# Splitting by thirds of the tokens in the mixing stage, and w_o in eight pieces in the output stage

**Profiler page.** The page is one execution under the profiler, slowest core; times in us unless marked ns, Lnnn a source line. Parts: engine busy times, 40 slices in busy tenths (PEclk is TensorE's granted clock), DMA queues, the critical chain, the costliest instruction groups (busy, mean ns, idle before and its releaser), DMA issues. The chain is left out here.

```text
span 1835.3 us, 26264 instructions
## 1 busy us (share of the span) xinstructions
PE 1483.1 (81%) x8937; PEld 1104.1 (60%) x8953; DVE 1085.2 (59%) x2196; ACT 682.4 (37%) x1338; POOL 315.4 (17%) x265
## 2 busy tenths in 40 slices
PE   3998776979979868887589999879970799999930
PEld 1886324868767734555479999834440577677710
DVE  2542754898888946676652322244542677777748
ACT  2211544464455324444241001111210566666634
POOL 0110772222222100000300000014323111010031
PEclk8998557999989969899779999989985899999975
DMA  8220336566555564512711010242106478972244
GB/s 341 62 79 12 98 131 224 178 223 211 196 181 199 172 225 167 143 44 40 295 55 64 31 63 31 74 188 80 46 26 207 141 280 321 365 297 102 83 164 171
DMA packets 81010, 275.81 MB, mean 150 GB/s; under 512 B 14365, under 2 KB 48608, under 8 KB 70160
## 3 DMA queue, kind: packets, MB, share of 16 engines
q1 hardware_dynamic: 63752, 175.92, 27.5%
q0 software_dynamic: 12416, 81.83, 13.0%
q10 hardware_dynamic: 4752, 16.91, 2.3%
HBM read 238.24 MB, written 80.37 MB: 174 GB/s over the span
## 5 line engine op out<-in xcount | busy, mean ns | idle before, releaser
L1176 DVE TENSOR_SCALAR_CACHE_REDUCE hits<-scores,search_ints 128x384 bf16<-128x384 f32 (+2 forms) x192 | 171.2, 941 | 1.8 <-DVE search_ints L1172 0.6
L2675 DVE TENSOR_TENSOR w_moe_rest<-w_moe,w_moe_high 128x1024 fp32r<-128x1024 f32 x128 | 151.5, 1220 | 20.5 <-ACT w_moe_high L2603 17.3
L2109 PE MATMUL ps<-w_o,mix 128*128 128x512 f32 x288 | 131.0, 616 | 18.9 <-DMA w_o<-w_o 18.9
L123 PE MATMUL ps<-h_high,w_mix_high 128*128 128x344 f32 x384 | 126.1, 328 | 19.2 <-DVE h_t_rest L2004 19.2
L2603 ACT CAST w_moe_high<-w_moe 128x1024 fp32r x128 | 131.4, 1046 | 15.3 <-PE ps L125 10.5
L124 PE MATMUL ps<-w_b_rest,hb_high 128*128 128x512 f32 (+1 forms) x384 | 130.9, 341 | 0.0
L124 PE MATMUL ps<-h_t_rest,w_mix_high 128*128 128x344 f32 x384 | 124.4, 324 | 0.0
L125 PE MATMUL ps<-h_high,w_mix_rest 128*128 128x344 f32 x384 | 124.2, 323 | 0.0
L2018 DVE TENSOR_TENSOR prod<-sig,ps 128x688 f32<-128x688 f32 x24 | 20.9, 871 | 170.8 <-ACT sig L1987 170.8
L2568 PE MATMUL ps<-w_moe,moe_hid_t 128*128 x256 | 115.1, 592 | 1.3 <-ACT moe_y L2622 1.3
L2109 PEld LDWEIGHTS ps<-w_o,mix 128*128 128x128 f32 x288 | 56.2, 197 | 88.4 <-issue 69.1
(11 more groups left out here) (444 smaller groups left out, 3572.7 us busy)
## 6 DMA issues: line engine op xcount, KB each, us to landing
w_moe<-w_moe SPq DMA_DIRECT2D x16, 2048.0 KB, 9.2
win_s<-win POOLq DMA_DIRECT2D x16, 1279.4 KB, 6.6
w_ada_late<-w_ada_late SPq DMA_DIRECT2D x16, 1024.0 KB, 5.0
w_moe<-w_moe SPq DMA_DIRECT2D x16, 1024.0 KB, 10.5
slot_rows<-moe_y ACTq DMA_DIRECT2D x32, 512.0 KB, 8.2
w_mix<-w_mix SPq DMA_DIRECT2D x10, 1408.0 KB, 5.9
xb<-x_tiles SPq DMA_DIRECT2D x24, 512.0 KB, 5.3
win_s<-win POOLq DMA_DIRECT2D x8, 1535.2 KB, 7.0
```

What stands on the lines that cost most here:

```text
L123: nc.tensor.matmul(out, w_high, x_high, start=start, stop=False)
L1176: ch.do(dve.tensor_scalar(hits[j % 2][:, 0:w], k.scores[:, k.score_off[j]:k.score_off[j] + w], level[:, j:j + 1].bitcast(F32), 0.0, ALU.is ...
L2109: last = nc.tensor.matmul(bank(k, 2 * u + c), mix[u][:, kk, :], w_o[:, kk, c * 512:(c + 1) * 512], start=kk == 0, stop=kk == KD - 1)
L2675: dve.tensor_tensor(w_lo[:, c, :], w[:, bass.ds(at + c * UW, UW)], w_hi[:, c, :].bitcast(F32), ALU.subtract)\
```

**Old kernel.**

| what | before |
|---|---|
| time, median of 3 runs (lowest to highest) | 1845.66 us (1841.85 to 1846.47) |
| the profiled execution: its own time / its span | 1837.1 / 1835.3 us |
| TensorE busy, share of the span | 1483.1 us, 81% |
| mixing stage, first DMA issue / first matmul | at 905.0 / 917.2 us |
| the eight loads of `h_t`, 512 KB each: issued | 905.4 to 909.0 us |
| the same, issue to landing, shortest / median / longest | 7.0 / 9.7 / 12.3 us |
| cast of one `h_high` tile (128x1032), ScalarE | 1.05 us |
| cast / subtraction of a whole slab (128x2816), VectorE | 1.62 / 3.09 us |
| sigmoid, product, sum of a column group | 0.75, 0.87, 0.52 us |
| the loop's first reload, which follows the first slab's last matmul | at 966.3 us |
| TensorE from 1000 to 1180 us: busy / matmuls / granted clock | 180.0 us / 1146 / 1.00 |
| TensorE from 918 to 933 us: busy / matmuls / granted clock | 8.99 us / 24 / 0.50 |
| TensorE from 1204 to 1240 us: busy / granted clock | 36.0 us / 0.95 |
| VectorE's wait for the output stage's last small load (`b_r`) | 21.7 us, up to about 1213.3 us |

**Reference program.**

```python
h = x * (1.0 + sc1) + sh1
# ga, gb: the last two column blocks of h @ w_in, 1024 columns each
mixed = (jax.nn.sigmoid(ga) * (ya @ w_up_a) + jax.nn.sigmoid(gb) * (yb @ w_up_b)) @ w_o
x = layer_norm(ALPHA * x + (1.0 + g1) * mixed, ln1_g, ln1_b)
h = x * (1.0 + sc2) + sh2
```

**Change tried.** In the mixing stage ScalarE scales and casts `h`, `ya` and `yb` one third of the columns after the other, and VectorE forms the rests in the same order. The first slab is split in two parts: the high part of its first 8 tiles on ScalarE, the rest of these on VectorE, and the other 14 tiles on VectorE after the fifth rest of `h`; later slabs too have a semaphore for each part. TensorE waits for `h`, `ya` and `yb` by thirds. The loop's loads of the first two slabs after the last are gone, and VectorE's last turn stands outside its loop. In the output stage `w_o` comes in eight DMAs of 512 KB with a semaphore each, and the first tile's product goes piece by piece into both of its banks.

```diff
@@ -1896,6 +1896,7 @@
     nc, sb, ins = k.nc, k.sb, k.ins
     CH = 3
     W = (T + NS) // CH
+    FIRST = KD
     retire(k)
     sb.off = k.mark_sparse
     h_t = sb("h_t", [P, KD, T + NS])
@@ -1916,7 +1917,7 @@
 
     S = k.semaphore
     x_loaded, w_loaded = [S(f"xn_loaded{kk}") for kk in range(KD)], [S("w_mix_loaded0"), S("w_mix_loaded1")]
-    high_ready = S("mix_high_ready")
+    high_ready, first_high, w_first = S("mix_high_ready"), S("mix_first_high"), S("w_mix_first_split")
     samples_ready = S("h_mix_samples_ready")
     h_raw, h_ready, y_split, w_split = S("h_mix_raw"), S("h_mix_ready"), S("ya_yb_split"), S("w_mix_split")
     mm_done, sig_done, taken = S("mix_products"), S("sigmoids_done"), S("mix_taken")
@@ -1937,20 +1938,19 @@
                 sp.dma_start(h_t[:, kk, 0:T], ins["xn_t"][:, kk, :]).then_inc(x_loaded[kk], 16)
             load(1, 1)
             clear_old(k, sp)
-            with sp.Fori(0, KD // 2) as i:
+            with sp.Fori(0, KD // 2 - 1) as i:
                 for u in range(2):
-
-                    src = sp.snap((2 * i + u + 2) % KD)
+                    src = sp.snap(2 * i + u + 2)
                     sp.wait_ge(mm_done, CH * (2 * i + u) + CH)
                     load(u, src)
             for u in range(2):
-                sp.wait_ge(w_loaded[u], 16 * (KD // 2 + 1))
+                sp.wait_ge(w_loaded[u], 16 * (KD // 2))
 
         @block.tensor
         def _(pe):
             with pe.Fori(0, KD // 2) as i:
                 for u in range(2):
-                    pe.wait_ge(w_split, 2 * i + u + 1)
+                    pe.wait_ge(w_first, 2 * i + u + 1)
                     for c in range(CH):
                         m = u * CH + c
                         pe.wait_ge(taken, i * (2 * CH) + m + 1)
@@ -1958,27 +1958,34 @@
                         out = banks(m)
                         sides = ((0, 8, h_hi, h_lo), (8, 8, h_hi, h_lo), (16, 4, ya_hi, ya_lo), (20, 2, yb_hi, yb_lo))
                         for b, (first, tiles, hi, lo) in enumerate(sides):
+                            if b == 1 and c == 0:
+                                pe.wait_ge(w_split, 2 * i + u + 1)
                             if b == 2:
-                                pe.wait_ge(y_split, 2)
+                                pe.wait_ge(y_split, 2 * (c + 1))
                             for a in range(tiles):
                                 if b == 0:
-                                    pe.wait_ge(h_ready, a + 1)
+                                    pe.wait_ge(h_ready, c * KD + a + 1)
                                 last = matmul_split(nc, out[:, b, 0:W], slab_hi[u][:, first + a, :], slab_lo[u][:, first + a, :],
                                                     hi[:, a, cols], lo[:, a, cols], a == 0, a == tiles - 1)
                         last.then_inc(mm_done, 1)
 
         @block.scalar
         def _(act):
-            for kk in range(KD):
-                act.wait_ge(x_loaded[kk], 16)
-                nc.scalar.activation(h_t[:, kk, 0:T], h_t[:, kk, 0:T], ACT.Identity, bias=k.mod_f[:, kk, NS:NS + 1],
-                                     scale=k.mod_f[:, KD + kk, NS:NS + 1]).then_inc(h_raw, 1)
-                if kk == 0:
-                    act.wait_ge(samples_ready, 1)
-                act.wait_ge(h_raw, kk + 1)
-                nc.scalar.copy(h_hi[:, kk], h_t[:, kk]).then_inc(high_ready, 1)
-            nc.scalar.copy(ya_hi[:], k.ya_t[:]).then_inc(high_ready, 1)
-            nc.scalar.copy(yb_hi[:], k.yb_t[:]).then_inc(high_ready, 1)
+            act.wait_ge(w_loaded[0], 16)
+            nc.scalar.copy(slab_hi[0][:, 0:FIRST], slab[0][:, 0:FIRST]).then_inc(first_high, 1)
+            for c in range(CH):
+                cols, prompt = slice(c * W, (c + 1) * W), slice(c * W, min((c + 1) * W, T))
+                for kk in range(KD):
+                    if c == 0:
+                        act.wait_ge(x_loaded[kk], 16)
+                    nc.scalar.activation(h_t[:, kk, prompt], h_t[:, kk, prompt], ACT.Identity, bias=k.mod_f[:, kk, NS:NS + 1],
+                                         scale=k.mod_f[:, KD + kk, NS:NS + 1]).then_inc(h_raw, 1)
+                    if c == CH - 1 and kk == 0:
+                        act.wait_ge(samples_ready, 1)
+                    act.wait_ge(h_raw, c * KD + kk + 1)
+                    nc.scalar.copy(h_hi[:, kk, cols], h_t[:, kk, cols]).then_inc(high_ready, 1)
+                nc.scalar.copy(ya_hi[:, :, cols], k.ya_t[:, :, cols]).then_inc(high_ready, 1)
+                nc.scalar.copy(yb_hi[:, :, cols], k.yb_t[:, :, cols]).then_inc(high_ready, 1)
             with act.Fori(0, KD // 2) as i:
                 for m in range(2 * CH):
                     n = i * (2 * CH) + m
@@ -1994,35 +2001,50 @@
             dve.tensor_tensor(h_t[:, :, T:T + NS], h_t[:, :, T:T + NS], k.mod_f[:, 0:KD, 0:NS], ALU.add).then_inc(samples_ready, 1)
             dve.wait_ge(samples_ready, 1)
 
+            def split_part(u, first, last):
+                part = slice(first, last)
+                return split(ch, dve, slab[u][:, part], slab_hi[u][:, part], slab_lo[u][:, part])
+
             def split_slab(u, loads):
                 dve.wait_ge(w_loaded[u], 16 * loads)
-                split(ch, dve, slab[u][:], slab_hi[u][:], slab_lo[u][:]).then_inc(w_split, 1)
-
-            split_slab(0, 1)
-            for kk in range(KD):
-                dve.wait_ge(high_ready, kk + 1)
-                dve.tensor_tensor(h_lo[:, kk], h_t[:, kk], h_hi[:, kk].bitcast(F32), ALU.subtract).then_inc(h_ready, 1)
-            dve.wait_ge(high_ready, KD + 1)
-            dve.tensor_tensor(ya_lo[:], k.ya_t[:], ya_hi[:].bitcast(F32), ALU.subtract).then_inc(y_split, 1)
-            dve.wait_ge(high_ready, KD + 2)
-            dve.tensor_tensor(yb_lo[:], k.yb_t[:], yb_hi[:].bitcast(F32), ALU.subtract).then_inc(y_split, 1)
+                split_part(u, 0, FIRST).then_inc(w_first, 1)
+                split_part(u, FIRST, 22).then_inc(w_split, 1)
+
+            dve.wait_ge(first_high, 1)
+            dve.tensor_tensor(slab_lo[0][:, 0:FIRST], slab[0][:, 0:FIRST], slab_hi[0][:, 0:FIRST].bitcast(F32), ALU.subtract)\
+                .then_inc(w_first, 1)
+            for c in range(CH):
+                cols = slice(c * W, (c + 1) * W)
+                for kk in range(KD):
+                    dve.wait_ge(high_ready, c * (KD + 2) + kk + 1)
+                    dve.tensor_tensor(h_lo[:, kk, cols], h_t[:, kk, cols], h_hi[:, kk, cols].bitcast(F32), ALU.subtract).then_inc(h_ready, 1)
+                    if c == 0 and kk == 4:
+                        split_part(0, FIRST, 22).then_inc(w_split, 1)
+                dve.wait_ge(high_ready, c * (KD + 2) + KD + 1)
+                dve.tensor_tensor(ya_lo[:, :, cols], k.ya_t[:, :, cols], ya_hi[:, :, cols].bitcast(F32), ALU.subtract).then_inc(y_split, 1)
+                dve.wait_ge(high_ready, c * (KD + 2) + KD + 2)
+                dve.tensor_tensor(yb_lo[:, :, cols], k.yb_t[:, :, cols], yb_hi[:, :, cols].bitcast(F32), ALU.subtract).then_inc(y_split, 1)
             ch.do(dve.memset(k.mix_t[:, :, T + NS:], 0.0))
             ch.wait()
-            with dve.Fori(0, KD // 2) as i:
-                ch.enter(i, 2 * CH + 2)
-                for u in range(2):
-                    for c in range(CH):
-                        m = u * CH + c
-                        n = i * (2 * CH) + m
-                        dve.wait_ge(sig_done, n + 1)
-                        ch.link(dve.tensor_tensor(prod[:], sig[:], banks(m)[:, 2:4, 0:W], ALU.mult))
-                        f = 2 * i + u
-                        dve.tensor_tensor(k.mix_t[:, bass.ds(f, 1), c * W:(c + 1) * W].rearrange("p a c -> p (a c)"),
-                                          prod[:, 0], prod[:, 1], ALU.add).then_inc(taken, 1)
-                        if c == 1:
-
-                            split_slab(1 - u, i + 1 + u)
-                ch.leave(KD // 2)
+            def columns(i, u, more=True):
+                for c in range(CH):
+                    m = u * CH + c
+                    n = i * (2 * CH) + m
+                    dve.wait_ge(sig_done, n + 1)
+                    ch.link(dve.tensor_tensor(prod[:], sig[:], banks(m)[:, 2:4, 0:W], ALU.mult))
+                    f = 2 * i + u
+                    dve.tensor_tensor(k.mix_t[:, bass.ds(f, 1), c * W:(c + 1) * W].rearrange("p a c -> p (a c)"),
+                                      prod[:, 0], prod[:, 1], ALU.add).then_inc(taken, 1)
+                    if c == 1 and more:
+                        split_slab(1 - u, i + 1 + u)
+
+            with dve.Fori(0, KD // 2 - 1) as i:
+                ch.enter(i, 2 * CH + 4)
+                columns(i, 0)
+                columns(i, 1)
+                ch.leave(KD // 2 - 1)
+            columns(KD // 2 - 1, 0)
+            columns(KD // 2 - 1, 1, False)
             dve.wait_ge(taken, KD * CH + 2)
 
     release_old(k)
@@ -2061,7 +2083,7 @@
     k.h2_d = nc.dram_tensor("h2_rows", [T + NS, D], F32).ap()
 
```

(14 more changed lines are left out.)

**After the run.** The kernel now needs 0.59% less time.

The changed kernel took 1832.71 us (median of 10 runs, 1827.08 to 1836.78) against 1842.61 us before in the same measurement (10 runs, 1836.98 to 1851.81). The ratio is 0.9941, with a 95% interval of 0.9921 to 0.9962, so 7 to 15 us were won. The forecast was 16.6 us.

The account below looks back on a forecast made before the run. The prediction took TensorE to bound both changed stages, after a start in which it starves. Gains of 5 us (mixing start), 3.6 (mixing end) and 8 (output stage) sum to 16.6 us, giving 1829 us, range 1820 to 1839.

Parts of the forecast that it names:

- The small operations on ScalarE: Mixing stage, start: a tile's third costs about 1.1 us, a third of everything 10.7; thirds done near 924, 935 and 946.
- The way in which the time might have not fallen: Mixing stage: short ScalarE instructions cost twice 1.1 us a tile, sigmoids come 20 us later, about 1849 us; slower had 0.03.
- The first slab: Mixing stage, start: TensorE idles some 7 us before the third column group, slab ends near 961, about 5 us won.
- The end of the mixing stage: w_o's issue, 4.3 us after the last sum behind the unused reload, shrinks to about 0.7, winning 3.6 us.
- The output stage: With w_o in pieces TensorE begins about 4 us after w_o's issue instead of 12.2, winning 8 us.
- nothing after that gives it back: After the summed gains at both stages: all 16.6 us are kept to the kernel's end.
- VectorE's 50.1 us of waiting: Output stage: VectorE waited 50.1 us for TensorE, so it has room, although its own start moves by only 3.6 us.

**Why the prediction was right in its sign and its range, and too large in its size.**

The forecast was 1829 us, by 5 us at the mixing stage's start, 3.6 us at its end and 8 us in the output stage. Measured were 1832.7 us and a ratio of 0.9941, 7 to 15 us won. That the time lies only 3.7 us from the forecast is in part luck: the forecast started from 1845.7 us, and in the measurement that decides the kernel before took 1842.6, so the won time, 9.9 us against 16.6, is the fairer test.

**The main cause of the gain** is that TensorE starves less at the seams of the two stages. The traces show three parts. The largest certain one is the reload that nobody used: w_o is issued 1.06 us after the last sum starts instead of 4.81, and with the reloads put back alone it was 4.95 again and the first product 3.8 us later. The start by thirds brings 3.1 us between the traces of before and after (first slab done 58.2 us after the stage's first issue against 61.3), and 1.6 us against a kernel in which only the old start was put back. The pieces of w_o bring 1.4 to 1.6 us of stage time between the traces that differ in them (182.2 us against 183.6 before and 183.8 with w_o in one load), and up to 3.1 us by the kernel with the old start, which has them too and took 180.7. These sum to some 7 to 10 us, in the lower part of the timed interval. The timed runs agree in direction but do not rank the parts: with the old start 3.9 us of the gain were lost, with w_o in one load 5.0, with the reloads 2.2, and all three intervals overlap that of the changed kernel.

**The small operations on ScalarE: right.** The forecast was 1.1 us for a third of a tile, and ScalarE done with the thirds 19, 30 and 41 us after the stage's first issue. The tiles came 1.27 us apart in the first third and 1.09 us in the others, and the thirds ended at 19.4, 30.0 and 40.6 us. The way in which the time might have not fallen, at twice that cost, did not arise.

**The first slab: right mechanism, too small a price.** The prediction said that the third column group would wait some 7 us for the first PSUM set, because the sigmoid stands behind all splits. It waited 6.54 us. The slab was forecast to end 56 us after the stage's first issue and ended at 58.2, so the term came out 3.1 us instead of 5, for two reasons. The prediction left 3 us from ScalarE's last cast to the return of the PSUM set (41 to 44 us); it took 4.6 (40.6 to 45.2), because VectorE still had the rests of `ya` and `yb` (1.59 and 0.87 us), the memset (0.86), the product (0.87) and the sum (0.52) in line. ScalarE's table load for the sigmoid (1.28 us), which the prediction did not have, was hidden beside them: the sigmoid was done 0.7 us before the memset. And the third group was given 12 us for matmuls that take 10.4 at the stage's pace, so 1.6 us for a fall of the clock; it took 13.0, with 4.8 us at 1.2 GHz in which 17 matmuls cost 2.1 us more than at that pace. That the wait and the slow stretch behind it are what the first third's gain is lost to was shown: with the first sigmoid, product and sum taken ahead of the last third, both were gone, the first slab ended 8.5 us sooner, and the ratio fell to 0.9893 (0.9872 to 0.9913), clear of the changed kernel's.

**The end of the mixing stage: right.** With the unused reload gone, 3.6 us were forecast; w_o was issued 3.75 us sooner after the last sum in the trace.

**The output stage: the step that failed.** The prediction counted all 8 us of TensorE's earlier start and said that "nothing after that gives it back". That was wrong: 1.4 us of stage time were left. TensorE did begin 8.0 us sooner, as forecast. But the prediction took VectorE's 50.1 us of waiting, a sum over the stage, as room at the stage's start, where there was none: VectorE's six preparations wait for the last small load, 22.8 us after w_o's issue, and the first tile's moments (its mean and variance) follow. ScalarE normalizes the first tile after that, and only then copies the third tile of mix. Before, TensorE reached the third product later than this chain; now it came first and waited 2.36 us, and did that product in 15.7 us instead of about 13.7. The first tile by pieces took 0.7 us more as well. So 8.0 us at the first product were 3.1 us at the third. A further 1.7 us went where a later product met a low clock: behind the third tile three products of six took 15.68 us instead of 13.98, before two of six. With the copies one turn earlier, and nothing else, the second and third products ran without a gap, the third ended 4.2 us sooner, and the stage took 176.3 us instead of 182.2, 7.4 us under that of before, nearly the forecast 8. This stands on the trace: the timed run moved by only 2 us, inside its interval. With this and the early sigmoid together the ratio was 0.9871 (0.9848 to 0.9894).

What stays open: why the clock falls in one turn of the output loop and not in another, and why it fell behind a wait of 2.36 us for the third product but not behind one of 3.40 us in the kernel with the old start; the thirds' worth within 1.6 to 3.1 us and the pieces' within 1.4 to 3.1; and the share of the first slab's split in the former.

**What to carry to other kernels.**

An engine that is made to start earlier is held by the next thing in order on its helpers: follow each buffer that it needs for its second and third round back through the in-order queue of the engine that fills or frees it, and see what stands ahead there. A sum of waiting over a stage says nothing about its first turn. Put cheap work that frees or fills buffers (a sigmoid of a finished group, a copy for the next tile) ahead of long or waiting work in that queue, and reckon with a slow stretch behind a wait on TensorE: it followed most of the waits for the third column group and the third product here, though not all.

**What the runs showed of the hardware.**

- A wait of 6.5 us on TensorE was followed by 4.8 us at 1.2 GHz. Ahead of the third product of the output stage, waits of 2.36 us (changed kernel), 2.62 us (reloads put back) and 2.99 us (early sigmoid) were followed by 15.53, 15.39 and 16.78 us at a mean granted clock of 0.89, 0.90 and 0.82; a wait of 3.40 us (old start put back) was followed by 13.84 us at 1.00, as in the kernel before, which had no wait there. So the length of the wait alone does not tell whether the clock falls.
- In the output loop the same product of 32 records took 13.98 us or 15.68 us, without a difference in the waits ahead of it (1.10 to 1.18 us in either case), and not at the same tiles in all kernels. Two or three of the six products behind the third met this in each of the eight traces, so intervals of one stage carry some 2 us of scatter.
- Eight DMAs of 512 KB instead of one of 4 MB delayed the last small load behind them by 0.4 us (22.8 against 22.3 us after w_o's issue; 22.7 to 23.0 in the six traces with pieces, 22.3 in the two without), though issuing them took 3.9 us instead of 0.3. So the issues did not set the pace there.
- In the changed kernel's mixing stage the table load took 1.28 us and began 0.02 us after the cast ahead of it ended; the sigmoid began 0.01 us after it. The Trainium skill, page "ScalarE: Activation LUTs", section "What ACT_TABLE_LOAD costs", gives about 1283 ns for the load, with which the trace agrees, and about 1380 ns more for a drain, of which the timeline here shows nothing.
